# Eleven products of constants in TensorE's waits while the experts are chosen

## The chip, the cores and the metric

One core of one Trainium2 chip runs the whole kernel. The metric is the time of one execution on the device in microseconds (us): the median of three runs of the kernel before is 1171.54 us (1170.84 to 1172.03). A profile of one more execution shows where its time goes.

## The reference

One trunk layer of a diffusion backbone, for 640 tokens (128 context tokens and 512 latent tokens) of width 1024, in float32. A token mixer (neighbourhood attention beside a gated DeltaNet) is followed by a mixture of experts. Only the second part matters here:

```python
def hier_moe(h, w_router_g, b_router_g, w_router_e, b_router_e, w_exp_gate, w_exp_up, w_exp_down):
    grp_logits = (h @ w_router_g).astype(f32) + b_router_g.astype(f32)
    grp = jnp.argmax(grp_logits, axis=-1)                     # 1 of 4 groups
    ...
    top_p, top_i = lax.top_k(jax.nn.softmax(in_grp, axis=-1), TOP_K)   # 2 of its 8 experts
    wts = p_grp * top_p / jnp.sum(top_p, axis=-1, keepdims=True)
    ...
    hid = (jax.nn.silu(jnp.einsum('bld,edf->blef', h, w_exp_gate))
           * jnp.einsum('bld,edf->blef', h, w_exp_up))
    hid = hid * combine[..., None].astype(h.dtype)
    return jnp.einsum('blef,efd->bld', hid, w_exp_down)
```

There are 32 experts with a hidden width of 256, so one expert's weights are 2 MB (gate and up together) and 1 MB (down).

## The kernel before

Each engine has its own program, and semaphores order them. The kernel holds 640 tokens as five tiles of 128. Up to about 850 us of the profile TensorE runs the token mixer, the output projection and the router's logits. Then the experts are chosen:

- `logit_turn` on TensorE (L2223) turns the logits of each tile; VectorE picks groups and experts (L1520 to L1544) and signals `chosen_ready`.
- TensorE counts with bf16 products how many tokens each expert has (L2239 to L2242). VectorE ranks the experts, gives every (token, expert) pair a slot in one of 18 tiles of rows (`TILES`), and signals `dest_ready` after L1573.
- TensorE makes the table of slots in ten f16 products (L2246). VectorE sets `route_ready`, turns the table into indices (L1582 to L1584), and signals `slots_ready`. GpSimd waits for `slots_ready` and starts to gather rows of tokens for the first four tiles (L739).
- Then stands barrier 3. `barrier(eng, n)` is a drain that adds 1 to a semaphore, and a wait until it has 4 for each barrier so far:

```python
def barrier(eng, n):
    eng.drain().then_inc(S["phase"], 1)
    eng.wait_ge(S["phase"], 4 * n)
```

GpSimd only adds its 1, early, and waits for nothing there. TensorE, VectorE and ScalarE drain and wait.

- Behind the barrier each engine reads the flag `dense` from SBUF and branches (TensorE: L2251 and L2252; VectorE: L1599 and L1600; ScalarE: L1067 and L1068). Dense code for crowded experts stands first and isn't run here; the code that is run stands behind it. VectorE has a list of small operations between the barrier and its branch (L1588 to L1596): the order in which weights are fetched, and the tokens' weights.

In the branch that runs, TensorE goes through the 18 tiles: `turn_rows` (eight transposes, L2299), `up` (L2311, 64 matmuls of 32 stationary columns each per tile), `turn_hidden` (L2319), `down_rows` (L2332). The first `up` waits for both halves of the turned rows: ScalarE copies one (L1091), VectorE the other (L1636). The weights of four experts are loaded before the branch (`SLOTS_W` = 4). SyncE issues each further load when TensorE has finished the tile that last uses the slot (`eup_mm` and L580 for gate and up, `down_mm` and L584 for down).

The constant block `const` lies in SBUF from the start, and `ident` is its first 128 columns. Bank 4 of PSUM, which the change writes, holds nothing that is read between the output projection and `turn_hidden(0)`.

Of the kernel before, what the change touches and what calls it, by code (L numbers as in the profile page):

```python
# [47 lines left out]
HALF = 512  # L48
# [61 lines left out]
def build(nc, t):  # L110
    with ExitStack() as ctx:
        arena = ctx.enter_context(nc.sbuf_tensor("arena", [P, 53200], F32))
        banks = [ctx.enter_context(nc.psum_tensor(f"bank{n}", [P, HALF], F32)) for n in range(8)]
# [9 lines left out]
        def cut(*shape):  # L123
            n = int(np.prod(shape))
            v = arena[:, top[0]:top[0] + n]
            top[0] += n
            assert top[0] <= 53200, top[0]
            if len(shape) == 2:
                v = v.rearrange("p (a b) -> p a b", a=shape[0])
            if len(shape) == 3:  # L130
                v = v.rearrange("p (a b c) -> p a b c", a=shape[0], b=shape[1])
            if len(shape) == 4:
                v = v.rearrange("p (a b c d) -> p a b c d", a=shape[0], b=shape[1], c=shape[2])
            return v

        const = cut(C_F32)
        ident, upper, lower = (const[:, o:o + P] for o in (C_IDENT, C_UP, C_LOW))
# [255 lines left out]
        def last_tile(q):  # L393
            return max(n for n in range(TILES) if q in [x for _, x in tile_parts(n)])
# [71 lines left out]
# [4 lines that stand above are left out]
# [1195 lines left out]
        def _(pe):  # L1665
            mm = nc.tensor.matmul
# [542 lines left out]
            def logits(part):  # L2209
# [8 lines left out]
                              start=(k < 2), stop=(k >= KC - 2))  # L2218
                last.then_inc(S["logit_mm"], 1)

            def logit_turn(tiles):
                for i in tiles:
                    last = mm(banks[7][:, i * N_LOGITS:(i + 1) * N_LOGITS], logit_part[:, tok0[i]:tok0[i] + P], sum36, start=True, stop=True)  # L2223
                return last
# [3 lines left out]
            logits(1)  # L2228
            pe.wait_ge(S["part0_ready"], 2)
            logit_turn((0, 1))  # L2230
            logits(2)
            pe.wait_ge(S["part1_ready"], 2)
            logit_turn((2, 3))
            pe.wait_ge(S["part0_ready"], 3)
            logit_turn((4,)).then_inc(S["logit_mm"], 1)
            pe.wait_ge(S["chosen_ready"], 1)
            n = T * N_EXPERTS
            chosen_flat = picked.rearrange("p t e -> p (t e)")
# [2 lines left out]
            for back in range(1, T):  # L2241
                last = mm(banks[1][:, back * N_EXPERTS:n + N_EXPERTS], ones_1, chosen_flat[:, 0:n + N_EXPERTS - back * N_EXPERTS], start=False, stop=(back == T - 1))  # L2242
            last.then_inc(S["logit_mm"], 1)
            pe.wait_ge(S["dest_ready"], 1)
            for a in range(2 * T):
                last = mm(banks[0][:, 256:256 + 2 * TILES], at_slot[:, a, :], named[:, a].rearrange("p n c -> p (n c)"), start=(a == 0), stop=(a == 2 * T - 1))  # L2246
            last.then_inc(S["logit_mm"], 1)
            barrier(pe, 3)


# [192 lines left out]
```

## Time and profile before

| | |
|---|---|
| median of three runs | 1171.54 us |
| lowest and highest | 1170.84, 1172.03 us |
| profiled execution | 1173.27 us, of which 1171.5 us from first to last instruction |
| granted clock of TensorE, mean over the span | 0.954 |
| TensorE matmuls busy | 1029.5 us (88%) |
| VectorE, ScalarE, GpSimd busy | 433.0, 311.7, 164.0 us |

The profile's rows are in microseconds from the first instruction; a line number stands for the line of the kernel that issued the instruction. PE is TensorE's matmuls, PEld its loads of stationary operands, DVE VectorE, ACT ScalarE, POOL GpSimd, SP SyncE; a name with a q behind it is the engine's sequencer, which runs waits, loads of registers and branches. The granted clock is a share of full speed: 1.00 is 2.4 GHz and 0.50 is 1.2 GHz.

### The profile page before, as it was taken

The numbers are of one execution on the slowest core, as the hardware profiler recorded it, in microseconds if no ns is written. First come the engines' busy times: TensorE is split into PE (matmuls) and PEld (weight loads), VectorE is DVE, ScalarE is ACT, GpSimd is POOL, SyncE is SP. The second block draws the span as 40 slices with busy tenths as digits, with TensorE's granted clock in tenths as the row PEclk, the third lists the DMA queues.
The fourth block names the chain that finished last, engine by engine and source line by source line (L and its number), as shares of the span: only waits on it lengthen the run. The fifth ranks groups of instructions, "written<-read, shape, count | busy, mean of one in ns | idle before, by whom it ended". The sixth has DMA issues, their size and how long they took to land.

```text
span 1171.5 us, 14600 instructions
## 1 busy us (share of the span) xinstructions
PE 1029.5 (88%) x5595; PEld 562.0 (48%) x5595; DVE 433.0 (37%) x845; ACT 311.7 (27%) x619; POOL 164.0 (14%) x257
## 2 busy tenths in 40 slices
PE   4999999999998889989999999999919997797870
PEld 2444456666554679988544444444513332232220
DVE  1433036787775864645501200224460111100116
ACT  4122144566652434324310000111211111111111
POOL 0100020011000327770300000000110121101110
PEclk9999999999999999999999999999959999988995
DMA  9821152436110111300371110142535999999956
GB/s 387 346 90 46 70 183 88 190 116 216 73 72 16 42 39 41 98 8 1 109 284 72 72 72 10 63 166 85 216 103 192 396 401 422 422 424 423 423 226 269
DMA packets 43644, 204.20 MB, mean 174 GB/s; under 512 B 16736, under 2 KB 22320, under 8 KB 31536
## 3 DMA queue, kind: packets, MB, share of 16 engines
q1 hardware_dynamic: 32576, 171.92, 37.3%
q0 software_dynamic: 10416, 30.45, 7.3%
q8 instruction: 48, 0.79, 0.3%
q10 hardware_dynamic: 576, 0.82, 0.2%
q14 instruction: 28, 0.23, 0.1%
HBM read 191.79 MB, written 19.76 MB: 181 GB/s over the span
## 4 chain that ended last, share of the span: by engine, by line
PE 75%; DVE 11%; issue 5%; DMA 5%; ACT 2%; POOL 2%; SPq 0%; POOLq 0%; DVEq 0%; ACTq 0%
PE bank L1717 25%; PE bank L2311 11%; PE bank L1839 7%; PE bank L2332 5%; PE bank L2156 3%; PE bank L2154 3%; PE bank L1681 2%; PE bank L1998 2%; PE bank L1888 2%; DMA arena<-in_w_up 2%; PE bank L2299 1%; PE bank L2008 1%; PE bank L1732 1%; DMA arena<-in_w_blocks 1%; PE bank L1824 1%
## 5 line engine op out<-in xcount | busy, mean ns | idle before, releaser
L1717 PE MATMUL bank<-arena 128*128 128x512 f32 x672 | 292.6, 591 | 0.0
L1717 PEld LDWEIGHTS bank<-arena 128*128 128x128 f32 x672 | 125.4, 189 | 151.8 <-issue 151.8
L2311 PE MATMUL bank<-arena 128*32 128x512 f32 x1152 | 140.5, 642 | 32.1 <-issue 30.8
L1839 PE MATMUL bank<-arena 128*128 128x320 f32 x384 | 120.0, 454 | 0.0
L2311 PEld LDWEIGHTS bank<-arena 128*32 128x32 f32 x1152 | 42.4, 117 | 117.9 <-issue 117.9
L1839 PEld LDWEIGHTS bank<-arena 128*128 128x128 f32 x384 | 69.7, 192 | 35.7 <-issue 11.2
L1649 DVE TENSOR_TENSOR arena<-arena,bank 128x256 f32<-128x256 f32 x18 | 7.6, 421 | 174.6 <-ACT arena L1104 174.6
L1493 DVE TENSOR_TENSOR arena<-arena,bank 128x512 f32<-128x512 f32 x10 | 6.9, 688 | 168.1 <-PE bank L2156 168.1
L2332 PE MATMUL bank<-arena 128*32 128x512 f32 x576 | 65.8, 595 | 1.0 <-DVE arena L1642 1.0
L1026 ACT ACTIVATE arena<-bank 128x512 f32<-128x512 f32 x20 | 12.0, 598 | 145.7 <-PE bank L1717 145.7
L1104 ACT ACTIVATE arena<-bank 128x256 f32<-128x256 f32 x18 | 6.9, 385 | 164.2 <-PE bank L2311 164.2
L746 POOL DMA_INDIRECT y_scratch<-arena x18 | 18.2, 1014 | 231.0 <-DVE arena L1642 221.1
L1206 DVE SCALAR_TENSOR_TENSOR arena<-arena 128x642 f32<-128x642 f32 x48 | 42.7, 889 | 1.7
L661 POOL TENSOR_TENSOR arena<-arena 128x512 f32<-128x512 f32 x30 | 36.9, 1231 | 38.8 <-PE bank L1998 31.8
L1681 PE MATMUL bank<-arena 128*32 128x512 f32 x192 | 24.8, 636 | 16.8 <-DMA arena<-in_w_blocks 16.8
L1888 PE MATMUL bank<-arena 128*128 128x512 f32 x80 | 37.6, 617 | 1.3 <-ACT arena L884 1.3
L847 ACT ACTIVATE arena<-bank 128x384 f32<-128x384 f32 (+1 forms) x40 | 17.9, 449 | 69.2 <-PE bank L1824 59.8
L1998 PE MATMUL bank<-arena 128*128 128x128 f32 x240 | 32.8, 293 | 3.8 <-ACT arena L972 3.8
L2154 PE MATMUL bank<-arena 128*128 128x512 f32 x80 | 36.0, 592 | 0.0
L2156 PE MATMUL bank<-arena 128*128 128x512 f32 x80 | 36.0, 591 | 0.0
L722 POOL DMA_DIRECT2D h_scratch<-arena x5 | 2.7, 535 | 233.2 <-DVE arena L1149 233.2
L2332 PEld LDWEIGHTS bank<-arena 128*32 128x32 f32 x576 | 17.1, 109 | 36.9 <-issue 36.9
(315 smaller groups left out, 1387.7 us busy)
## 6 DMA issues: line engine op xcount, KB each, us to landing
arena<-in_w_up SPq DMA_DIRECT2D x32, 2048.0 KB, 18.1
arena<-in_w_blocks SPq DMA_DIRECT2D x27, 2048.0 KB, 8.0
arena<-in_w_down SPq DMA_DIRECT2D x32, 1024.0 KB, 21.9
arena<-y_scratch SPq DMA_DIRECT2D x10, 512.0 KB, 7.3
arena<-in_bias POOLq DMA_DIRECT2D x3, 1536.0 KB, 10.7
arena<-mod_scratch POOLq DMA_DIRECT2D x8, 512.0 KB, 10.9
arena<-in_x SPq DMA_DIRECT2D x5, 512.0 KB, 7.0
gram_scratch<-arena SPq DMA_DIRECT2D x10, 256.0 KB, 2.5
```

Of the source, the lines that this page charges most:

```text
L661: step(pool.tensor_tensor(mask_of(p, n, d), U["gramT"][p % 2], level_mask[:, d, n - 1, :].unsqueeze(1).to_broadcast([P, H_B, P]), ALU.mult ...
L746: pool.indirect_dma_start(out=t["y_scratch"], out_offset=bass.IndirectOffsetOnAxis(ap=slots[:, 1, o:o + 1], axis=0), in_=rows_out[o % 3], ...
L1206: step(v.scalar_tensor_tensor(y, xc[:, c % 2, j:j + YC], conv_w[:, c, j:j + 1], y, ALU.mult, ALU.add), "conv_ready" if j == CONV_K - 1 els ...
L1681: last = mm(banks[6 if j < 4 else 4][g * GROUP:(g + 1) * GROUP, :], silu_cT[:, k, :], w[:, k, :], start=(k < 4), stop=(k >= 4))
L1717: last = mm(bank, hT[:, k, tok0[i]:tok0[i] + P], w[:, k, :], start=(k == 0), stop=(k == KC - 1))
L1839: last = mm(banks[5 + half][:, 0:HTOK], w[:, k, :], hT[:, k, half * HTOK:(half + 1) * HTOK], start=(k == 0), stop=(k == KC - 1))
L1888: last = mm(banks[4 + i % 2][:, :], hT[:, k, tok0[i]:tok0[i] + P], w[:, k, :], start=(k == 0), stop=(k == KC - 1))
L1998: last = mm(banks[2 * d][:, h * P:(h + 1) * P], mask_of(p, n, d)[:, h], U["inv"][:, h], start=True, stop=True)
L2154: mm(banks[b][:, :], oaT[:, k, tok0[i]:tok0[i] + P], w[:, k, :], start=(k == 0), stop=(k == 3))
L2156: last = mm(banks[b + 1][:, :], obT[:, k, tok0[i]:tok0[i] + P], w[:, 4 + k, :], start=(k == 0), stop=(k == 3))
L2311: last = mm(banks[2 + e % 2][at, :], rowsT[e % 2][:, k, at], eup[expert % SLOTS_W][:, k, :], start=(k == 0), stop=(k == KC - 1))
L2332: last = mm(banks[6 + n][at, :], hidT[:, e % 2, k * P + at.start:k * P + at.stop], edown[expert % SLOTS_W][:, k, n * HALF:(n + 1) * HALF], ...
```

## The change

TensorE gets a helper that multiplies the identity with the first 512 columns of the constants and writes bank 4. It's called in three places: four products before the wait for `chosen_ready`, three before the wait for `dest_ready`, four before barrier 3. Nothing reads what they write, and no semaphore is added.

```diff
+            def keep_busy(n):
+                for _ in range(n):
+                    mm(banks[4][:, :], ident, const[:, 0:HALF], start=True, stop=True)
...
             logit_turn((4,)).then_inc(S["logit_mm"], 1)
+            keep_busy(4)
             pe.wait_ge(S["chosen_ready"], 1)
...
             last.then_inc(S["logit_mm"], 1)
+            keep_busy(3)
             pe.wait_ge(S["dest_ready"], 1)
             for a in range(2 * T):
                 last = mm(banks[0][:, 256:256 + 2 * TILES], at_slot[:, a, :], ...)
             last.then_inc(S["logit_mm"], 1)
+            keep_busy(4)
             barrier(pe, 3)
```

## Rows read from the trace of the kernel before

**Rows 1.** The page: TensorE's granted clock in 40 slices of the span.
```profile
PEclk9999999999999999999999999999959999988995
```

**Rows 2.** Busy time by stretch (us, then each engine), granted clock, DMA share, GB/s.
```profile
846.00:850.00 4.00, 3.99 (x43) 3.23 (x42) 1.05 (x2) 0.64 (x2) 3.40 (x2) 1.00 0.97 413
850.00:854.00 4.00, 0.00 (x0) 0.00 (x0) 3.39 (x16) 1.50 (x2) 0.00 (x0) 0.66 0.80 316
854.00:858.00 4.00, 0.71 (x6) 0.53 (x6) 2.73 (x11) 1.70 (x3) 0.00 (x0) 0.50 0.00 0
...
878.00:882.00 4.00, 4.00 (x24) 1.07 (x20) 0.00 (x0) 0.00 (x0) 0.00 (x0) 0.50 0.02 4
882.00:886.00 4.00, 4.00 (x44) 1.32 (x40) 0.00 (x0) 0.00 (x0) 0.00 (x0) 1.00 0.00 0
```

**Rows 3.** The chain that ended last, 864 to 890 us: start, us, what.
```profile
868.27 4.01 DMA arena<-h_scratch,arena
...
872.33 1.33 PE bank L2299 x5
873.66 2.28 issue
...
876.78 0.70 DVE arena L1636
...
877.62 9.22 PE bank L2311 x62
```

**Rows 4.** TensorE's timeline, 846 to 878 us: start, us, instructions, wait before them.
```profile
849.07 0.92 PE L2223 MATMUL bank<-arena 128*128 128x36 f32 x6
856.45 0.31 PE L2239 MATMUL bank<-arena 128*128 128x160 bf16 x1 [6.46 <-DVE arena L1544]
...
865.70 0.48 PE L2246 MATMUL bank<-arena 128*128 128x36 f16 x10 [8.54 <-DVE arena L1573]
```

**Rows 5.** The chain over the whole span: eight-matmul pieces, and a later up.
```profile
346.63 5.07 PE bank L1888 x8
...
626.88 3.44 PE bank L2154 x8
...
900.87 7.02 PE bank L2311 x64
```

**Rows 6.** Four single lines: count, duration in ns (min/median/max), first and last start.
```profile
L2251 PEldq TENSOR_LOAD <-arena x1: 483/483/483, 867.4 to 867.4; - x1
...
L2252 PEldq COMPARE_BRANCH  x1: 3720/3720/3720, 868.0 to 868.0; - x1
...
L1599 DVEq TENSOR_LOAD <-arena x1: 539/539/539, 871.6 to 871.6; - x1
...
L1600 DVEq COMPARE_BRANCH  x1: 72/72/72, 872.2 to 872.2; - x1
```

**Rows 7.** VectorE's timeline, 865 to 890 us.
```profile
867.49 0.96 DVE L1588 TENSOR_TENSOR arena<-arena 1x784 f32<-1x784 f32 x1
...
871.38 0.17 DVE L1596 TENSOR_TENSOR arena<-arena 128x5 f32<-128x5 f32 x1
876.78 0.69 DVE L1636 COPY arena<-bank 128x512 f32<-128x512 f32 x1 [5.23 <-PE bank L2299]
```

**Rows 8.** TensorE's timeline, 984 to 1125 us: two ups behind waits.
```profile
1041.59 8.78 PE L2311 MATMUL bank<-arena 128*32 128x512 f32 x64 [2.81 <-issue]
...
1058.00 7.09 PE L2311 MATMUL bank<-arena 128*32 128x512 f32 x64 [2.67 <-issue]
```

**Rows 9.** DMA queues by packets in 873.3 to 875.94 us: packets, MB, share of 16 engines.
```profile
q8 instruction: 1, 0.02, 2.2%
q14 instruction: 1, 0.01, 0.7%
```

**Rows 10.** Busy time by stretch of the experts' stage, columns as in the second group.
```profile
968.00:1118.00 150.00, 121.35 (x978) 42.17 (x980) 17.36 (x29) 18.61 (x38) 17.34 (x17) 0.92 1.01 422
```

**Rows 11.** SyncE's timeline, 880 to 972 us: the first loads behind the barrier.
```profile
887.76 9.26 SPq L580 DMA_DIRECT2D arena<-in_w_up  x2
```

## The prediction

> **What bounds the kernel now.** I read the page first for the clock: of 40 slices only a few are below 9, and the one from 849 to 879 us is one of two at 5 [rows 1]. The table by stretch shows why that one matters: the clock is 1.00 (2.4 GHz) while TensorE works on the logits, falls inside 850 to 854 while TensorE does nothing, stays at 0.50 (1.2 GHz), and is back at 1.00 only from 882 [rows 2]. The chain of work says who sets the end there: VectorE's routing until 867 us, then the gather of the first rows, transposes, a gap of 2.28 us that nothing releases, VectorE's copy L1636, and the first `up`, 9.22 us long [rows 3]. A later `up` of the same 64 matmuls takes 7.02 [rows 5]. So the low clock costs 2.2 us in the first `up`, and little before it, since VectorE and the gather decide there. All time won or lost up to the first `up` reaches the end: the DMA engines stand still (share 0.00 and 0.02) until TensorE frees a slot for weights, and from then on they fill the rest of the stage (1.01 at 422 GB/s from 968 to 1118) [rows 2, 10]. A first `up` that is later by some time shifts all those loads by as much.
>
> **The change, part by part.** One product of a 128x128 by a 128x512 block in f32 is two matmuls with a load each: the eight L2154 matmuls are four such products and take 3.44 us at full clock [rows 5]. So four products cost 3.44 us at 2.4 GHz and 6.88 at 1.2 GHz, three cost 2.58 or 5.16.
>
> *First four.* TensorE ends L2223 at 850.0 and waits 6.46 us for VectorE [rows 4]. They run 850.0 to 853.4 and cost nothing. Without that cover they would cost their 3.44. A wait of 3.0 us is left.
>
> *Counting products* L2239 to L2242: 0.71 us at half clock [rows 2]. If the clock holds until then, part of it goes; bounds 0 and 0.36, I take 0.2, since it may fall again in the 3.0 us. They're on the chain, so -0.2.
>
> *Three more* stand in the 8.54 us wait for `dest_ready` [rows 4]: from 857.0 to 859.6, or 862.2 at half clock. Cost nothing; 3 to 6 us of the wait are left.
>
> *The ten products L2246* take 0.48 us and start at 865.5 (865.7 less 0.2). Unchanged.
>
> *Last four, before the barrier.* Nothing covers these. TensorE's drain must wait for them, and VectorE, ScalarE and TensorE wait for the drain. Before, the last to arrive was VectorE: TensorE's load behind the barrier stands at 867.4 and VectorE's L1588 at 867.49 [rows 6, 7]. Now TensorE starts the four at 865.9. Bounds: 3.44 at full clock, 6.88 at half. The nearest row is L1888, eight such matmuls behind a wait, with the clock coming back on the way: 5.07 [rows 5]; there other work had begun a little earlier, so I take 5.5. End 871.4; with about 0.3 for the last result, drain and semaphore the barrier opens at 871.7 instead of 867.4: 4.3 us late (2.2 to 5.7).
>
> What is late next: *VectorE* has its list L1588 to L1596 behind the barrier, 867.4 to 871.55, so 4.15 us, then its load of 0.54, then the branch [rows 6, 7]. The list now ends at 875.85 and the branch starts at 876.4. What the branch costs until VectorE runs again the trace doesn't show: its own row is 0.07 us, and it had up to 4.6 us (872.2 to 876.8) before L1636 was released by TensorE [rows 6, 7]. TensorE's branch row is 3.72 [rows 6]. Bounds 0.1 and 4.6. Code packets of the other engines are half as long as TensorE's (0.01 MB against 0.02) [rows 9], so I take 2.8, under TensorE's. VectorE is ready for L1636 at 879.2 (876.5 to 881.0).
>
> The Trainium skill's page "Runtime: NRT & Kernel Launch", section "Instruction fetch mechanics", says that a taken branch out of the fetched pages waits for a DMA to bring the target page. TensorE's 3.72 us row agrees with that, and VectorE's 0.07 shows nothing of it; by the page VectorE pays as well, by its bare row the copy could start at 876.5.
>
> *TensorE* itself: load 0.48 and branch 3.72 end 4.3 us after the barrier [rows 6], so at 876.0 instead of 871.7. There it waited for the gather (872.3) [rows 3]; now the rows lie ready. Eight transposes at half clock take 2.1 us (1.33 for five) [rows 3]. The gap of 2.28 holds exactly one code packet of queue 8 [rows 9], and TensorE has no wait there: I read it as the end of a block of code. Eleven products add 44 instructions ahead, so the block ends elsewhere; I take the gap as gone from here. TensorE is done at 878.1; with the gap still there, 880.4. ScalarE's copy waits only for the first four transposes and has no list, so it isn't last.
>
> *The first `up`.* L1636 starts at 879.2 instead of 876.8: +2.4. Its clock: between the last product (871.4) and the transposes (876.0) TensorE has nothing to do for 4.6 us. After a wait of 2.81 us a later `up` took 8.78, after 2.67 it took 7.09 [rows 8]. So I expect the clock down again, and 9.2 for the first `up` as before: 0 (bounds -2.2 and +1).
>
> *Sum:* -0.2 + 2.4 + 0 = +2.2, and with half a chance more that some of the gap is met again, I say +2.3 us. The profiled execution took 1173.27 us (1171.5 of span and 1.8 around it), 1.7 above the median; it becomes 1175.6, and the median 1173.8. About 0.2% (2.3 us) is what a measurement of this kernel can tell from no change, so this stands on the edge.
>
> **Rivals.**
> *The clock holds.* If the products keep 2.4 GHz through to the first `up`, the last four take 3.44, the barrier opens at 869.6, VectorE is ready at 877.1 (+0.3), and the first `up` takes 7.0 (-2.2), counting -0.2: -2.1, 1169.4; with a cheaper branch -2.8. It decides if 4.6 us without work leave the clock up. Against it stands [rows 8]; for it, that three waits become shorter. The Trainium skill's "TensorE: Matmul & The Clock Gate", section "HAM oscillation — how this bites in real kernels", says that gaps between groups of matmuls bring the half clock back and work must be kept together. By that rule filling gaps helps, but the one after the last products isn't filled.
> *The gap stays.* TensorE is done at 880.4: +3.6 less 0.2, so +3.4, or up to +4.6 if VectorE's branch costs as much as it can: 1175 to 1176.2. For it: [rows 9] show a fetch there, not why.
> *No net effect.* VectorE's branch is as short as its row, TensorE decides at 877 with transposes nearer full clock, and the shorter waits bring the clock back sooner in the first `up`: 0 to +0.9, 1172.
>
> **How the numbers follow.** Main case 0.65, within it +1.2 to +3.6 and half above 2.3. Gap stays or branch dear 0.17 (slower). No net effect 0.11 (same). Clock holds 0.07, more than half of it faster by over 0.2%. Slower 0.33 + 0.17 = 0.50; faster 0.05; same the rest, 0.45. Predicted 1173.8. The range leaves out most of the clock case and the dearest branch: 1171.6 to 1176.2.
>
> **What would show it.** The barrier: VectorE's L1588 near 871.8, TensorE's branch row near 872.3. L1636 near 879, released by nothing of TensorE's if VectorE's branch decides. The 2.28 us gap gone from L2299. Granted clock 0.50 for at least part of 866 to 871 and again around 877 to 882; the first `up` near 9 us. The first load of weights (L580 at 887.8 [rows 11]) 2 us later, and the distance from it to the end unchanged. Wrong would be: L1588 below 869, a first `up` near 7.0, or an end that doesn't follow the first load.

## The result

Over 20 runs each, the changed kernel takes 1175.22 us in the median and the kernel before 1172.81: a ratio of 1.0022 with a 95% interval of 1.0013 to 1.0031, that is 1.5 to 3.6 us slower. The profiled execution has a span of 1174.0 us against 1171.5. In the changed kernel `logit_turn` stands at L2227, the products at L2223, the counts at L2244 to L2247, the ten products at L2252, TensorE's load and branch at L2258 and L2259, the transposes at L2306, `up` at L2318; VectorE's lines are as before.

The chain of the changed kernel from the end of routing to the second `up` (start, us, what), against [rows 3]:

```profile
865.65 0.16 PEld bank L2252 x3
865.81 6.60 PEldq L468
872.41 4.52 issue
876.92 1.98 PE bank L2306 x8
878.91 0.96 issue
879.86 0.70 DVE arena L1636
...
880.70 9.26 PE bank L2318 x60
...
891.92 1.45 PE bank L2318 x9
```

Where GpSimd's gather led the chain before, TensorE's drain (L468) is on it now, for 6.60 us. Behind it stand 4.52 us of load and branch, the transposes without their gap, and 0.96 us in which VectorE isn't ready for its copy. TensorE's timeline shows the products (start, us, instructions, wait before them), against [rows 4]:

```profile
850.02 3.68 PE L2223 MATMUL bank<-arena 128*128 128x512 f32 x8
856.65 0.24 PE L2244 MATMUL bank<-arena 128*128 128x160 bf16 x1 [2.95 <-DVE arena L1544]
...
856.95 4.52 PE L2223 MATMUL bank<-arena 128*128 128x512 f32 x6
865.65 0.48 PE L2252 MATMUL bank<-arena 128*128 128x36 f16 x10 [4.18 <-DVE arena L1573]
865.97 6.40 PE L2223 MATMUL bank<-arena 128*128 128x512 f32 x8
```

The first seven lie inside the waits, as forecast. The last four have no wait to hide in: they end at 872.37, 5 us behind VectorE's last instruction ahead of the barrier (L1584, done at 867.31). The table by stretch gives the clock they had (columns as in the second group of rows before), against [rows 2]:

```profile
850.00:854.00 4.00, 3.70 (x10) 1.44 (x9) 3.22 (x15) 1.50 (x2) 0.00 (x0) 1.00 0.81 324
854.00:858.00 4.00, 1.35 (x9) 0.80 (x10) 2.94 (x12) 1.70 (x3) 0.00 (x0) 0.98 0.00 0
858.00:862.00 4.00, 3.47 (x5) 0.98 (x3) 3.66 (x11) 0.00 (x0) 0.00 (x0) 0.60 0.01 2
862.00:866.00 4.00, 0.34 (x11) 0.35 (x11) 3.73 (x9) 0.00 (x0) 0.00 (x0) 0.83 0.00 0
866.00:870.00 4.00, 4.00 (x10) 1.80 (x7) 1.10 (x7) 0.00 (x0) 1.46 (x2) 0.50 0.01 2
870.00:874.00 4.00, 2.37 (x4) 0.64 (x2) 1.54 (x2) 0.00 (x0) 2.63 (x3) 0.82 0.80 212
874.00:878.00 4.00, 1.08 (x5) 1.08 (x6) 2.21 (x7) 0.00 (x0) 0.00 (x0) 0.61 0.42 139
878.00:882.00 4.00, 2.19 (x13) 0.95 (x15) 0.69 (x1) 0.60 (x1) 0.00 (x0) 0.50 0.01 4
882.00:886.00 4.00, 4.00 (x28) 1.16 (x24) 0.00 (x0) 0.00 (x0) 0.00 (x0) 0.61 0.00 0
```

The clock comes and goes. It stays up under the first four and the wait behind them (1.00, 0.98), is down for most of the next three (0.60), up for most of the wait behind those (0.83), and down again when the last four start. These run at 0.50 for the most part and bring it back (0.82 from 870 to 874), and TensorE's 4.55 us of drain, load and branch lose it again before the first `up`. VectorE's timeline shows who waited for the drain, against [rows 7]:

```profile
872.43 0.96 DVE L1588 TENSOR_TENSOR arena<-arena 1x784 f32<-1x784 f32 x1 [5.12 <-PEq L468]
...
879.86 0.69 DVE L1636 COPY arena<-bank 128x512 f32<-128x512 f32 x1 [3.44 <-PE bank L2306]
```

L1636's 3.44 us are put down to TensorE, whose transposes had ended at 878.89, a microsecond earlier. VectorE's own branch came after its delayed list:

```profile
L1600 DVEq COMPARE_BRANCH  x1: 72/72/72, 877.0 to 877.0; - x1
```

From it (877.03) to the copy it is 2.83 us, so I take the branch as what came last; the experiments bear that out. SyncE's first load, against [rows 11], stands 3.12 us later, as the first `up` (3.08) does:

```profile
890.88 9.25 SPq L580 DMA_DIRECT2D arena<-in_w_up  x2
```

### The profile page after: what moved, and what is told of

It is laid out like the page before. It is cut to its first block, busy times and chain, and to the rows that moved or that the text cites. A ratio compares the mean times of both kernels' runs of the same rounds, so it can differ in the third digit from the quotient of the medians.

```text
span 1174.0 us, 14644 instructions
## 1 busy us (share of the span) xinstructions
PE 1043.3 (89%) x5617; PEld 566.6 (48%) x5617; DVE 432.8 (37%) x845; ACT 311.6 (27%) x619; POOL 163.9 (14%) x257
## 4 chain that ended last, share of the span: by engine, by line
PE 76%; DVE 10%; issue 5%; DMA 3%; ACT 2%; POOL 2%; SPq 1%; PEldq 1%; DVEq 0%; POOLq 0%; ACTq 0%; PEld 0%
PE bank L1717 25%; PE bank L2318 12%; PE bank L1839 7%; PE bank L2339 5%; PE bank L2156 3%; PE bank L2154 3%; PE bank L1681 2%; PE bank L1998 2%; PE bank L2306 2%; PE bank L1888 2%; PE bank L2008 1%; PE bank L1732 1%; PE bank L1824 1%; DMA arena<-in_w_blocks 1%; PE bank L1808 1%
## 5 line engine op out<-in xcount | busy, mean ns | idle before, releaser
L2318 PE MATMUL bank<-arena 128*32 128x512 f32 x1152 | 141.1, 645 | 32.1 <-issue 29.8
L2318 PEld LDWEIGHTS bank<-arena 128*32 128x32 f32 x1152 | 42.0, 117 | 118.7 <-issue 118.7
```

The source lines that it names most:

```text
L2318: last = mm(banks[2 + e % 2][at, :], rowsT[e % 2][:, k, at], eup[expert % SLOTS_W][:, k, :], start=(k == 0), stop=(k == KC - 1))
```

## The experiments

Every ratio is against the kernel before, run beside it on the same chip. Executions of one kernel differ by some 3 to 8 us (the kernel before, above: 1170.38 to 1175.15), and in the profiles the routing itself begins at other times, so single profiles are compared by distances inside them: from the start of the ten products to VectorE's copy, and the length of the first `up`. The copy is VectorE's first, L1636; the line numbers move by a few from kernel to kernel (L1638 where gathers are held). "4, 3, 4" counts the products in the three places of the change. "Held" is that GpSimd starts the gathers of tiles 1 to 3 behind VectorE's first copy.

| kernel | ten products | copy | distance | first up | ratio (95%) |
|---|---|---|---|---|---|
| before | 865.70 | 876.78 | 11.08 | 9.22 | |
| the change: 4, 3, 4 | 865.65 | 879.86 | 14.21 | 9.26 | 1.0022 (1.0013 to 1.0031) |
| 4, 3 | 864.38 | 875.29 | 10.91 | 9.16 | 0.9991 (0.9983 to 1.0000) |
| last 4 alone | 864.08 | 878.04 | 13.96 | 9.10 | 1.0026 (1.0015 to 1.0037) |
| before, code moved | 865.53 | 876.89 | 11.36 | 8.90 | 1.0000 (0.9988 to 1.0012) |
| 4, 3, 4 behind the barrier | 866.19 | 876.96 | 10.77 | 8.78 | 0.9988 (0.9975 to 1.0002) |
| the change, gap back | 863.37 | 878.62 | 15.25 | 9.64 | 1.0039 (1.0026 to 1.0053) |
| 4, 3, 8 | 865.35 | 881.80 | 16.45 | 8.37 | 1.0055 (1.0042 to 1.0068) |
| before, held | 863.70 | 873.83 | 10.13 | 9.75 | 0.9998 (0.9989 to 1.0008) |
| before, code moved, held | 868.67 | 878.04 | 9.37 | 9.81 | 0.9985 (0.9974 to 0.9995) |
| 4, 3, held | 865.68 | 875.37 | 9.69 | 8.41 | 0.9985 (0.9972 to 0.9998) |
| 4, 3, 4 behind, held | 866.83 | 876.33 | 9.50 | 7.09 | 0.9972 (0.9959 to 0.9985) |
| 7, 8, 4 behind, 2, held | 863.64 | 872.99 | 9.35 | 7.10 | 0.9980 (0.9968 to 0.9992) |
| 4 behind, held | 865.50 | 874.73 | 9.23 | 7.09 | 0.9980 (0.9967 to 0.9992) |

**Is it the last four?** One kernel without them, one with them alone:

```diff
             last.then_inc(S["logit_mm"], 1)
-            keep_busy(4)
             barrier(pe, 3)
```

> Leaves out the four products ahead of the barrier and keeps the other seven. If those four alone cost the time (they hold the barrier), VectorE's L1588 is back at 867.4 and nothing is lost. If besides the 2.28 us gap among the first transposes is the end of a block of code, it stays gone, since 28 instructions still stand ahead: TensorE has the transposes done at 874.2, VectorE's list and branch decide at about 874.9, and the first up starts at 875.8 instead of 877.6: 1.8 to 2.0 us faster than before (ratio 0.9984). If the gap belongs to the branch and not to the place in the code, it is met again and the time is that of before within 0.3 us. If the products cost time by being run at all, this is slower than before by some 7/11 of 2.4 us, 1.5 us.

```diff
             logit_turn((4,)).then_inc(S["logit_mm"], 1)
-            keep_busy(4)
             pe.wait_ge(S["chosen_ready"], 1)
...
-            keep_busy(3)
             pe.wait_ge(S["dest_ready"], 1)
```

> Only the four products ahead of the barrier. If they are the cost: barrier at 872 to 872.8, first up at 880.3 to 881, 2.4 to 3 us slower than before, like the whole change (ratio 1.002 to 1.0026). If the first seven share in the cost, or help by the clock, it differs from the whole change by over 0.5 us.

TensorE's timeline with the four alone, and VectorE's copy without them:

```profile
864.40 6.13 PE L2223 MATMUL bank<-arena 128*128 128x512 f32 x8
```

```profile
875.29 0.69 DVE L1636 COPY arena<-bank 128x512 f32<-128x512 f32 x1 [5.05 <-issue]
```

The four alone cost 1.0026, as the eleven do within the intervals; without them nothing is lost. So they are the cost. But the first kernel isn't 1.9 us faster: its copy comes 10.91 us after the ten products, not 9.2. The gap of 2.28 us is gone there too, and little is won by it.

**Is the gap the end of a block of code, and what is it worth?** The next kernel executes what the kernel before does. The un-run dense branch is longer:

```diff
             with pe.If(is_dense > 0):
+                for _ in range(22):
+                    mm(banks[4][:, 0:32], ones_1, ones_1[:, 0:32], start=True, stop=True)
```

> The kernel before, with 22 small products put into the dense branch, which is not run: nothing executed differs, but the code of the branch that is run stands 44 instructions later. If the gap of 2.28 us is the end of a block of code, it is gone from the first transposes, and the first up starts at about 875.8, 1.8 to 2.0 us faster than before (ratio 0.9984). If the gap belongs to the branch itself, no change: 877.6 and a ratio of 1.0000 within 0.0005.

Half of that came true. TensorE's timeline has the eight transposes in one piece:

```profile
872.09 1.97 PE L2301 MATMUL bank<-arena 128*128 128x128 f32 x8 [6.08 <-DMA arena<-h_scratch,arena]
```

and still VectorE copies at 876.89, with nothing of TensorE's to wait for:

```profile
876.89 0.69 DVE L1636 COPY arena<-bank 128x512 f32<-128x512 f32 x1 [5.51 <-issue]
```

So in the kernel before two things ended close together: TensorE's gap, and VectorE's branch, which takes 4.3 to 4.9 us from its row to the copy where nothing of TensorE's is waited for (4.43 with the first seven alone, 4.89 here, 4.29 with four behind the barrier). How close can be estimated by the packets of queue 14, one of the two that fetch code: with the first seven alone one starts between 873.4 and 873.5, and the copy stands 1.8 to 1.9 us behind it. In the kernel before, the packet of [rows 9] starts between 874.8 and 874.9, so by the same distance, an estimate, VectorE was ready at 876.6 to 876.8; TensorE was done at 876.75. Taking one away shows the other.

The same un-run products in the changed kernel, 106 of them, complete 256 added instructions:

```diff
             with pe.If(is_dense > 0):
+                for _ in range(106):
+                    mm(banks[4][:, 0:32], ones_1, ones_1[:, 0:32], start=True, stop=True)
```

> The whole change, with 106 small products put into the dense branch, which is not run: 212 instructions, so that with the 44 of the change (256 in all) a block of code ends where it did before. If the 2.28 us gap is the end of a block, it is back among the first transposes: they start near 876.9, end near 881.3, and TensorE decides the copy L1636 at 881.3 instead of 879.9: 1.5 us slower than the whole change, 3.5 to 4 us slower than before (ratio 1.0033). If not, the time of the whole change (1.0022).

The chain of that kernel has the gap again, at the same place among the transposes:

```profile
874.47 1.33 PE bank L2308 x5
875.80 1.99 issue
877.78 0.81 PE bank L2308 x3
...
878.62 0.70 DVE arena L1636
```

The copy comes 15.25 us after the ten products against 14.21: in these two profiles the gap costs a microsecond beyond VectorE's own lateness. The runs don't resolve that, since 1.0039 and the change's 1.0022 have intervals that overlap. The other way round the gap's loss won nothing by itself (1.0000 above). That the gap goes with the place of the code is shown; that it is the end of a block is the reading that fits. 256 more instructions bring it back, as blocks of 256 would, or of a shorter length that divides 256; other lengths weren't tried.

**Does the drain hold VectorE?** Eight products ahead of the barrier in place of four:

```diff
-            keep_busy(4)
+            keep_busy(8)
             barrier(pe, 3)
```

> The whole change with eight products ahead of the barrier instead of four: the suspected cost doubled. Barrier theory: the four more run mostly at full clock, so the barrier opens 3.4 to 4 us later, at about 876, and so does all behind it; 5.5 to 6.5 us slower than before (ratio 1.005). If the drain is not what holds VectorE, the ratio stays near 1.0022.

TensorE's and VectorE's timelines:

```profile
865.67 8.36 PE L2223 MATMUL bank<-arena 128*128 128x512 f32 x16
```

```profile
874.09 0.96 DVE L1588 TENSOR_TENSOR arena<-arena 1x784 f32<-1x784 f32 x1 [7.08 <-PEq L468]
```

It does: L1588 waits 7.08 us for the drain, where it waited 5.12. The eight took only 1.96 us more than the four in the profiled execution, not 3.4 to 4, because the clock rose earlier under them (0.73 from 866 to 870 against 0.50); over all runs the ratio is 1.0055, as expected.

**Why does VectorE's branch take 4.3 to 4.9 us in some kernels and 2.8 in others?** It took 2.83 and 2.85 where the last four (of the change, and alone) had delayed it until the gathers were all but over. So the gathers of tiles 1 to 3 are held:

```diff
                 for e in range(TILES + 3):
                     if e < TILES:
+                        if e == 1:
+                            pool.wait_ge(S["rowsT_ready2"], 1)
                         if e >= 4:
```

> The kernel before, where GpSimd starts the gathers of the second to fourth tile only when VectorE has made its first copy L1636; the gather of the first tile is as before. VectorE took 4.3 to 4.9 us from its branch to the copy while the gathers ran, and 2.83 to 2.85 where they had ended. If the gathers delay VectorE's code, it is ready at about 875.0 here; but the 2.28 us gap still keeps TensorE until 876.7, so the copy stands at 876.8 and the time is that of before (ratio 1.0000 within 0.0005). If the gap is made by the gathers too, both go and the copy comes 1.5 us sooner.

TensorE's timeline shows the gap shorter, 1.19 us instead of 2.28, so the copy comes 0.95 us sooner, between the two expectations:

```profile
870.47 1.33 PE L2301 MATMUL bank<-arena 128*128 128x128 f32 x5 [6.29 <-DMA arena<-h_scratch,arena]
872.99 0.80 PE L2301 MATMUL bank<-arena 128*128 128x128 f32 x3 [1.19 <-issue]
874.66 9.75 PE L2313 MATMUL bank<-arena 128*32 128x512 f32 x64 [0.88 <-DVE arena L1638]
```

The ratio of 0.9998 doesn't resolve this: the first `up` was 0.5 us longer in that profile, by the clock. With both causes taken away:

> Both: code moved by 44 instructions that are not run, and the gathers of the second to fourth tile held. If two things that end together set the copy before, gap and slow branch, then taking both away brings it to 875.0 or sooner, 1.6 to 2 us faster than before (ratio 0.9985), while each alone gives nothing. If the branch is slow for another reason than the gathers, 876.8 again and a ratio of 1.0000.

0.9985, and the copy 1.71 us sooner, at 9.37. From VectorE's branch (875.07) to the copy (878.04) it is 2.97 us instead of 4.89, and in the four further held kernels below 2.8 to 3.3. The DMA queues (packets, MB, share of 16 engines) say where the time is. With the gathers running, code moved, 872.1 to 875.0 us: VectorE branched at 872.0, and no packet of code queue 14 comes among the 318 of the gathers:

```profile
q0 software_dynamic: 318, 0.71, 80.8%
q8 instruction: 1, 0.02, 2.0%
```

With the gathers held, 876.1 to 878.0 us, one microsecond behind the branch:

```profile
q14 instruction: 1, 0.01, 1.7%
```

That holding the gathers makes the branch shorter is shown. That it is the code's packet waiting among theirs is what these rows suggest, not more.

**Can the products earn something?** Behind the barrier they run while TensorE's sequencer loads the flag and branches, and nobody waits for them:

```diff
-            keep_busy(4)
             barrier(pe, 3)
+            keep_busy(4)
```

> All eleven products, the last four behind the barrier in place of ahead of it, so that they run while TensorE's sequencer loads the flag and branches. Barrier theory: L1588 at 867.4, the products end at 870.9 (full clock) to 874.3 (half); with the clock back on the way about 873, transposes 873 to 874.2, VectorE decides at 874.9, first up at 875.8 and, with only 1.6 us idle ahead of it, at full clock: 7.1 us instead of 9.2. 3.5 to 4 us faster than before (ratio 0.9967). If the clock falls again all the same: 1.9 us faster. If products anywhere near the barrier cost their time: slower than before.

Its timeline on TensorE, around the first `up`:

```profile
867.96 5.62 PE L2223 MATMUL bank<-arena 128*128 128x512 f32 x8 [1.28 <-DVEq L468]
873.41 1.04 PE L2306 MATMUL bank<-arena 128*128 128x128 f32 x8
877.79 8.78 PE L2318 MATMUL bank<-arena 128*32 128x512 f32 x64 [3.35 <-DVE arena L1636]
```

The clock came back (transposes in 1.04 us instead of 1.97), then TensorE waited 3.35 us for VectorE, and the first `up` still took 8.78, since the clock was down again for most of 878 to 882:

```profile
878.00:882.00 4.00, 4.00 (x24) 1.20 (x20) 0.00 (x0) 0.00 (x0) 0.00 (x0) 0.58 0.00 0
```

The ratio is 0.9988 where 0.9967 was expected, and its interval reaches 1.0002. With the gathers held that wait is shorter, and three kernels show what is had by it, beside one with held gathers and no product near the barrier. All four have the lines of the held gathers above. Against the change, the first has

```diff
-            keep_busy(4)
             barrier(pe, 3)
```

> The first seven products, none near the barrier, and the gathers of the second to fourth tile held until VectorE's first copy. The copy comes as with moved code and held gathers, 9.4 us after the ten products L2252 begin instead of 11.1: 1.7 us sooner than before; the first up still at half clock for part (9.2 us). About 1.9 us faster than before (ratio 0.9984). If the seven products were worth something by the clock, it would be 3 us or more.

the second has

```diff
-            keep_busy(4)
             barrier(pe, 3)
+            keep_busy(4)
```

> Seven products in the waits, four behind the barrier, gathers held. Behind the barrier alone the products brought the clock back, but TensorE then waited 3.35 us for VectorE's copy and the clock fell again in the first up (8.78 us). With the gathers held the wait is 1.6 to 1.9 us. If the length of that last wait is what lost the clock, the first up takes 7.1 us: 1.5 us (copy) and 2 us (clock) faster than before, ratio 0.9968. If the clock isn't to be had by products at all, ratio 0.9985.

the third, with every wait filled, has

```diff
-            keep_busy(4)
+            keep_busy(7)
             pe.wait_ge(S["chosen_ready"], 1)
...
-            keep_busy(3)
+            keep_busy(8)
             pe.wait_ge(S["dest_ready"], 1)
...
-            keep_busy(4)
             barrier(pe, 3)
+            keep_busy(4)
...
                 turn_rows(0)
+                keep_busy(2)
```

> Seven and eight products in the two waits (6.0 of 6.5 us and 6.9 of 8.5 us at full clock), four behind the barrier, two more behind the first transposes, gathers held: no wait over 2 us is left from 850 us to the first up. Clock 1.00 all through, first up 7.1 us: 4 us faster than before (ratio 0.9965), less scattered than the others. If the products overrun a wait at half clock, TensorE is late with the counts and it is slower.

and the last has only the four behind the barrier:

```diff
-            keep_busy(4)
             pe.wait_ge(S["chosen_ready"], 1)
...
-            keep_busy(3)
             pe.wait_ge(S["dest_ready"], 1)
...
-            keep_busy(4)
             barrier(pe, 3)
+            keep_busy(4)
```

> As the version with seven products in the waits, four behind the barrier and gathers held, but without the seven. If the seven do nothing by themselves, the four behind the barrier start at half clock either way, end 5.5 us later, and the first up takes 7.1 us: ratio 0.9972 again. If the seven are needed to have the clock come back in time, the four end up to 1 us later, the transposes with them, and the first up has the clock fall or rise within it (8 to 9 us): ratio 0.9985 to 0.999.

The timeline of four, three and four behind, held:

```profile
868.59 5.60 PE L2225 MATMUL bank<-arena 128*128 128x512 f32 x8 [1.28 <-DVEq L468]
874.02 1.04 PE L2308 MATMUL bank<-arena 128*128 128x128 f32 x8
877.17 7.09 PE L2320 MATMUL bank<-arena 128*32 128x512 f32 x64 [2.11 <-DVE arena L1638]
```

and of the four alone behind the barrier, held:

```profile
867.26 5.92 PE L2225 MATMUL bank<-arena 128*128 128x512 f32 x8 [1.28 <-DVEq L468]
873.02 1.04 PE L2306 MATMUL bank<-arena 128*128 128x128 f32 x8
875.57 7.09 PE L2318 MATMUL bank<-arena 128*32 128x512 f32 x64 [1.51 <-DVE arena L1638]
```

The table by stretch of the first of them, in place of the 0.58 above:

```profile
878.00:882.00 4.00, 4.00 (x44) 1.52 (x40) 0.00 (x0) 0.00 (x0) 2.82 (x3) 1.00 0.51 134
```

The first `up` runs at full clock, 2.1 us shorter, and the copy comes 1.6 to 1.9 us sooner than before: 0.9972 and 0.9980, faster than both kernels. The seven products in the earlier waits show no gain: without them the first `up` is as short, and the two intervals overlap. Filling all waits with 15 and two more gains nothing further either (0.9980 where 0.9965 was expected; its profile has the copy at 9.35 and the `up` at 7.10, like the others). Held gathers with the seven alone give 0.9985, what held gathers give with moved code. What the full clock adds to that is read from the profiles (an `up` of 7.1 us against 8.41); the intervals of 0.9985 and of these three overlap.

## Why the prediction was right

*First four, three more, counts.* As forecast: hidden, and from the counts to the ten products 9.00 us instead of 9.25 (856.65 to 865.65; before 856.45 to 865.70 [rows 4]), the 0.2 us of the sum.

*Last four and the barrier.* The step that carries the result, and the kernels with and without them show it. Its size was 0.9 low: 6.40 us, near the bound of 6.88 at half clock, where I took 5.5 by a row of 5.07. The 0.3 for drain and semaphore was 0.06, so L1588 stands at 872.43 instead of 871.8.

*VectorE's branch.* Taken at 2.8, measured 2.83, by luck. The reason given, a shorter packet of code, isn't what the runs show: before, by the estimate above, the same branch took about 4.5 us, nearly all the room that I gave as its upper bound, and it is the gathers' end that shortened it. So the last four, by coming late, also gave back some 1.7 us.

*TensorE's path.* Branch 3.82 us, transposes in 1.98 without a gap, done at 878.9 (forecast 878.1). That the gap goes with the place of the code is shown by moving code that isn't run, both ways; the end of a block is the reading that fits. Holding the gathers shortened it too (1.19 us), which the prediction doesn't have. What it hid was missed: in [rows 3] I read L1636 as released by TensorE, where VectorE was ready only about then itself.

*The first `up`.* 9.26 as forecast, with the clock lost in the 4.55 us behind the last products. The Trainium skill's "TensorE: Matmul & The Clock Gate", section "HAM oscillation — how this bites in real kernels", that gaps between groups of matmuls bring the half clock back, agrees with the pair of kernels whose last wait was 3.35 us (`up` 8.78) and 2.11 us (7.09).

*The sum.* +2.2 at the first `up`, measured +3.1 there. The sum takes the 0.2 us of the counts twice: the ten products at 865.5 have it already, so the copy at 879.2 is +2.4 and needs nothing taken off. The other 0.7 are mostly the last four. The span grew by 2.5 and the median by 2.4, so some 0.6 us did not reach the end in the profiled pair. That is within the scatter of what follows: from the end of the first `up` to the end of the span it is 283.7 to 285.0 us in all fourteen profiles (284.7 before, 284.0 in the change), whatever was changed ahead of it. So a later first `up` shifts the rest, as forecast, within that scatter. That the median's +2.4 lies so close to the +2.3 of the forecast is in part luck: the last four were too cheap and the 0.2 was taken off twice, against drain and semaphore too dear, 0.1 for a gap that wasn't met, and the scatter. The 1175.22 lies 1.4 above the forecast of 1173.8 mostly because that started from three runs of the kernel before (1171.54), which takes 1172.81 over twenty.

*Rivals.* "The clock holds" fell, and the runs say why: not because products can't hold it, but because these stand ahead of a barrier and a branch. "The gap stays" was made true by moving code, and costs about a microsecond in the profile; its upper price of +4.6 has no sum behind it, since VectorE ready at 881.0 is +4.2. "No net effect" is outside the interval.

## What to carry to other kernels

Work that only keeps an engine busy was free here in waits that were known to be long, and was not free ahead of a drain that others wait for. Behind the barrier, beside the engine's own branch, the same four products cost nothing that could be measured, and paid once nothing else lost the clock again. Where a chain shows one releaser, ask how close the next one was: here a gap and a branch slowed by gathers had to be taken away together before the time clearly moved, and the low clock behind them showed only then.

## What was not expected of the hardware

- A gap of 2.28 us in straight-line code moved away when 44 instructions that are never run were added ahead of it, and came back (1.99 us) at 256.
- VectorE's branch row is 0.07 us long in every profile; from it to the next instruction it took 2.83 to 4.89 us where nothing else held that instruction. The low end agrees with the Trainium skill's "Runtime: NRT & Kernel Launch", section "Instruction fetch mechanics", where a taken branch waits for the fetch of its target.
- In the kernel with all waits filled the clock fell once all the same, while matmuls ran. Its table by stretch has 0.58 from 866 to 870, behind 4 us with the ten small products and two waits:

```profile
862.00:866.00 4.00, 1.07 (x13) 0.68 (x13) 3.52 (x12) 0.00 (x0) 0.00 (x0) 1.00 0.00 0
866.00:870.00 4.00, 4.00 (x7) 1.65 (x6) 3.19 (x8) 0.00 (x0) 1.14 (x1) 0.58 0.29 83
```
